# Gate and up of a feed-forward layer by Strassen's seven products, down in four rounds

### What is the reference?

```python
def swiglu_ffn(h, w_gate, w_up, w_down):
    hid = jax.nn.silu(jnp.einsum('bsd,df->bsf', h, w_gate)) * jnp.einsum('bsd,df->bsf', h, w_up)
    return jnp.einsum('bsf,fd->bsd', hid, w_down)

h = layer_norm(DEEPNORM_ALPHA * x + mix, ln1_g[l], ln1_b[l])
x = layer_norm(DEEPNORM_ALPHA * h + swiglu_ffn(h, w_gate[l], w_up[l], w_down[l]), ln2_g[l], ln2_b[l])
```

### What does the change do?

The first four blocks of gate and up are computed as before. The other 82 form 41 pairs; gate and up of a pair are two matrices in turn, 82 in all. Each is a 2x2 block product: the two groups of tokens, the two halves of the depth (16 blocks of channels each) and the two blocks of the pair. Seven products of half depth give it. The sums of the input (`XA`, `XB`, `XC`, and two in place) are built once, ten of 4x480 or 4x544 elements while the first matrix runs; the five sums of the weights (2048 elements each, three into `WS`, two in place in the slots) are built by VectorE for each matrix, one matrix ahead. All are rounded to bfloat16. VectorE puts the products together in float32 (`CT`), ScalarE takes two of them out of PSUM and makes the SiLU, and VectorE multiplies. The gated product goes to memory (`hd`) and comes back in four rounds of 24, 27, 27 and 8 blocks after all of gate and up.

```diff
-ROUNDS = (20, 20, 19, 19, 8)
+ROUNDS = (24, 27, 27, 8)
+NPAIR = (NFB - FIRST) // 2
+NMAT = 2 * NPAIR
@@ memory: tiles over one another
+        x11, x22, x21, x12 = (m.new(f"x{q}", [128, 16, G], BF16) for q in ("11", "22", "21", "12"))
+        self.XQ = [[x11, x12], [x21, x22]]
...
+        self.HT = [[(h22, 0), (h11, 0), (ha, 0)], [(h21, 0), (h12, 0), (hc, 0), (hb, 0)], [(ha, 0), (h11, 0), (h22, 0), (hb, 3)], [(hc, 0)]]
...
+    def xop(self, i):
+        x11, x22, x21, x12 = self.XQ[0][0], self.XQ[1][1], self.XQ[1][0], self.XQ[0][1]
+        return (x22, x11, self.XA, self.XB, self.XC, x12, x21)[i]
+    def wop(self, m, i):
+        f1, f2 = self.F["st", m, 0], self.F["st", m, 1]
+        if i < 3:
+            return self.WS[i][:, :]
+        f = (f2[0], f1[1], f1[0], f2[1])[i - 3]
+        return self.SL[f.slot][:, f.c0:f.c0 + 2048]
@@ TensorE, for each of the 82 matrices
+def pe_products(pe, k, S, m):
+    raw = k.F["st", m, 0] + k.F["st", m, 1]
+    for i in range(7):
+        key = ("sm", m, i)
+        pe_unit_free(pe, k, S, key)
+        if i < 5:
+            pe.wait_ge(*S.w_sum.at((m, i)))
+        else:
+            f = raw[(0, 3)[i - 5]]
+            pe.wait_ge(*S.slot_ld[f.slot][f.half].at(f))
+        if m == 0 and i >= 2:
+            pe.wait_ge(*S.x_sum.at(i))
+        w, x = k.wop(m, i), k.xop(i)
+        for c in range(k.NCH):
+            for kc in range(16):
+                mm = pe.matmul(k.unit(key, c), lhsT=w[:, kc * 128:(kc + 1) * 128], rhs=x[:, kc, c * k.CW:(c + 1) * k.CW],
+                               start=(kc == 0), stop=(kc == 15))
+        mm.then_inc(*S.c_mm.inc(("sp", m, i)))
@@ VectorE
+def dve_wadd(v, k, S, m, i):
...
+    if i < 3 and m:
+        v.wait_ge(*S.c_mm.at(("sp", m - 1, i)))
+    v.tensor_tensor(out=k.wop(m, i), in0=k.SL[fa.slot][:, fa.c0:fa.c0 + 2048], in1=k.SL[fb.slot][:, fb.c0:fb.c0 + 2048],
+                    op=op).then_inc(*S.w_sum.inc((m, i)))
+XPLAN = ([(4, 0), (4, 1), (5, 0)], [(5, 1), (5, 2)], [(5, 3), (6, 0)], [(6, 1), (6, 2)], [(6, 3)], [], [])
+WPLAN = ([], [], [], [0], [1], [2], [3, 4])
+def dve_products(v, k, S, m):
...
+    for i in range(7):
+        v.wait_ge(*S.c_mm.at(("sp", m, i)))
+        if i == 2:
+            v.wait_ge(*S.s_copy.at((m, 1)))
...
+            v.tensor_tensor(out=c11, in0=ps[2], in1=c12, op=ALU.subtract).then_inc(*S.comb_v.inc((m, "v")))
+            v.tensor_tensor(out=c22, in0=ps[2], in1=c21, op=ALU.subtract).then_inc(*S.comb_v.inc((m, "u")))
+        elif i == 3:
...
+            add(c22, c22, 3, "u6")
+        elif i == 4:
+            add(c11, c11, 4, "v7")
+        elif i == 5:
...
+            add(c22, c22, 5, "22")
+            add(c12, c12, 5, "12")
+            if up:
...
+                hid(1, 1, "22", s22, c22)
+                hid(0, 1, "12", s12, c12)
+        elif i == 6:
...
+            add(c11, c11, 6, "11")
+            add(c21, c21, 6, "21")
+            if up:
+                hid(0, 0, "11", s11, c11)
+                hid(1, 0, "21", s21, c21)
+        if m == 0:
+            for x in XPLAN[i]:
+                dve_xsum(v, k, S, *x)
+        if m + 1 < NMAT:
+            for w in WPLAN[i] if m == 0 else [i] if i < 5 else []:
+                dve_wadd(v, k, S, m + 1, w)
@@ TensorE, down
+    for m in range(NMAT):
+        pe_products(pe, k, S, m)
+    for r in range(NPAR):
...
+                        if dc == 0 and gi == 0 and c == 0 and fi % 4 == 0:
+                            pe.wait_ge(*S.h_ld(r, fi // 4).at(("h", r, fi)))
@@ TensorE, the mean ahead of the final down
-    pe.wait_ge(*S.c_ev.at(("u", 1 if f else 0, NFB - 1)))
+    for g, (f0, n0) in enumerate(k.hgroups(NPAR)):
+        pe.wait_ge(*S.h_ld(NPAR, g).at(("h", NPAR, f0)))
@@ SyncE's queue: the gated product out and in (groups of four blocks)
+    for m in range(1, NMAT - 1, 2):
+        sp_hp(sp, k, S, m)
+    sp.wait_ge(*S.hf_st.at(FIRST - 1))
+    for g, (f0, n) in enumerate(k.hgroups(0)):
+        if g % 2 == 0:
+            sp.wait_ge(*S.c_mm.at(("sp", NMAT - 1, g // 2)))
+        sp_hid(sp, k, S, 0, g)
+    sp_hp(sp, k, S, NMAT - 1)
...
     for n in range(3):
         sp_pin(sp, k, S, n)
+    for g in range(len(k.hgroups(1))):
+        sp_hid(sp, k, S, 1, g)
     for n in range(64 * NPAR):
...
+        if r == 1 and n % 64 == 0:
+            for g in range(len(k.hgroups(2))):
+                sp_hid(sp, k, S, 2, g)
+        if r == 2 and n % 64 == 0:
+            for g in range(len(k.hgroups(NPAR))):
+                sp_hid(sp, k, S, NPAR, g)
+        if r == 2 and gi and dc >= 2:
+            sp_fin(sp, k, S, 0, dc - 2)
```

More of the change, by code:

```diff
@@ new lines, in memory @@
+        self.XQ = [[x11, x12], [x21, x22]]
+        m = Mem(nc, tag + "c", xoff)
+        self.XC = m.new("xsc", [128, 16, G], BF16)
+        self.XB = m.new("xsb", [128, 16, G], BF16)
+        self.CT = [[m.new(f"ct{q}{i}", [128, G], F32) for i in range(4)] for q in range(2)]
+        self.XA = m.new("xsa", [128, 16, G], BF16)
+        assert m.cur == xoff + 128 * G
+        m = Mem(nc, tag + "f", xoff)
+        self.HF = m.new("hf", [128, FIRST, T], BF16)
+        m = Mem(nc, tag + "d", slot0 + 6 * 8192)
@@ new lines, in memory, with tiles @@
+        self.WS = [m.new(f"ws{i}", [128, 2048], BF16) for i in range(3)]
+        self.HP = [nc.alloc_sbuf_tensor_at(f"{tag}hp{i}", [128, T], BF16, offset=o) for i, o in enumerate((roff + 128 * G, m.cur))]
+        assert roff + 128 * G + 2 * T <= nc.sbuf_top and m.cur + 2 * T <= slot0 + 8 * 8192
+        def tiles(name, at):
+            return nc.alloc_sbuf_tensor_at(tag + name, [128, 8, T], BF16, offset=at)
+        q = 32 * G
+        ha, h11, h22 = tiles("ha", xoff + 3 * q), tiles("h11", roff), tiles("h22", roff + q)
@@ L302, in memory @@
-        m = Mem(nc, tag + "m", roff)
-        self.MH = [m.new(f"mh{i}", [128, 32, G], BF16) for i in range(2)]
-        self.WB = m.new("wb", [128, ROUNDS[-1]], F32)
+        assert kind or m.cur <= xoff + 2 * q
         m = Mem(nc, tag + "w", slot0 + WOS * 8192)
@@ L312, in memory @@
         assert m.cur <= slot0 + 8 * 8192
[L313 to L319, removed]
+        f0 = top - 128 * self.FIN[0]
+        f2 = top - 128 * self.FIN[2]
+        f1 = f2 - 128 * self.FIN[1]
+        assert f0 >= roff + 2 * q and f1 >= xoff + 2 * q + 4 * T
+        self.FACC = [nc.alloc_sbuf_tensor_at(f"{tag}facc{f}", [128, 32, self.FIN[f]], F32, offset=o) for f, o in enumerate((f0, f1, f2))]
         nt = max(self.FIN)
-        self.MEANB = m.new("meanb", [128, T], F32)
+        m = Mem(nc, tag + "g", xoff + q)
         self.FSQC = [m.new(f"fsqc{i}", [128, nt], F32) for i in range(3)]
@@ L324, in memory, with mh, hid, hgroups @@
         self.RSTD = m.new("rstd", [128, nt], F32)
+        assert m.cur <= xoff + q + 10 * T
+    def mh(self, gi, p):
+        return self.XQ[p // 16][gi][:, p % 16, :]
+    def hid(self, r, fi):
+        t, i = self.HT[r][fi // 8]
+        return t[:, i + fi % 8, :]
+    def hgroups(self, r):
+        n = len(self.rounds[r])
+        return [(f, min(4, n - f)) for f in range(0, n, 4)]
+    def xop(self, i):
[7 more added lines that the diff above has]
+        return self.SL[f.slot][:, f.c0:f.c0 + 2048]
     def pool_mul(self, f):
@@ L799, in units @@
                         self.pool.append(("ln_end", None))
-                        ring = Ring([5, 6, 7] + [ring.next() for _ in range(WOS)])
+                        ring = Ring([5] + [ring.next() for _ in range(WOS)])
                     take((q, gi, fb), pairs)
@@ L805, in units @@
             pin.clear()
[L806 to L816, removed]
-                    self.c_slot(("ws", n), W_DW + NPAN + n, ring, ("ws", n))
[L818 to L825, removed]
+        for m in range(NMAT):
+            fb, w = FIRST + m // 2 * 2, W_UP if m % 2 else W_GT
+            for q in range(2):
+                self.F["st", m, q] = self.load_slot(w + fb + q, ring)[1]
+            f1, f2 = self.F["st", m, 0], self.F["st", m, 1]
+            for f, i in ((f1[0], 5), (f1[1], 4), (f2[0], 3), (f2[1], 6)):
+                f.end = ("sp", m, i)
+            for i in range(7):
+                take(("sm", m, i), pairs)
@@ new lines, in units @@
+        last = NPAR - 1
+        order = [ring.next() for _ in range(6)]
+        ring = Ring(order[:4] + [6, 7] + order[4:])
+        for r in range(NPAR):
+            for dc in range(32):
+                if r == last and dc == 20:
+                    used = [ring.next() for _ in range(8)]
+                    tail_slots, ring = used[:5], Ring(used[5:])
+                if r == 0 and dc in (4, 5):
+                    self.pool.append(("st_end", dc))
+                self.c_panel(("dn", r, dc), W_DW + 32 * r + dc, 64 * len(self.rounds[r]), ring, ("dn", r, dc, 1))
+                if r == last and dc >= 24 and dc - 24 < 5:
+                    self.c_slot(("dn", self.rounds[NPAR][dc - 24]), W_DW + NPAN + dc - 24, Ring([tail_slots[dc - 24]]), ("fn", 2, 31))
+                for gi in range(2):
```

(122 more changed lines are left out.)

81 lines of the change are left out of this document (54 added, 27 removed).

### What did one profiled run look like?

The page is one execution under the profiler, slowest core; times in us unless marked ns, Lnnn a source line. Parts: engine busy times, 40 slices in busy tenths (PEclk is TensorE's granted clock), DMA queues, the critical chain, the costliest instruction groups (busy, mean ns, idle before and its releaser), DMA issues.

```text
span 5919.7 us, 112633 instructions; the slowest of 8 cores (5911.2 to 5919.7 us)
## 1 busy us (share of the span) xinstructions
PE 5708.2 (96%) x46725; PEld 4552.1 (77%) x46764; DVE 1826.5 (31%) x2655; ACT 818.4 (14%) x1920; POOL 646.4 (11%) x1119
## 2 busy tenths in 40 slices
PE   6999989999989989999999999999999999999997
PEld 4666566677778878888888888888888888888884
DVE  4999953336544500001100011100011100023118
ACT  0001133346413410000000000000000000000006
POOL 1000000000211110001100001000001000011026
PEclk9999999999999999999999999999999999999998
DMA  7535354453899974448844448844458844369755
GB/s 130 107 69 106 64 116 90 85 103 98 188 182 213 211 146 71 72 72 193 192 79 79 79 79 193 193 79 79 79 101 197 166 72 72 61 141 203 152 106 170
DMA packets 318257, 723.48 MB, mean 122 GB/s; under 512 B 34736, under 2 KB 105392, under 8 KB 317744
## 3 DMA queue, kind: packets, MB, share of 16 engines
q0 software_dynamic: 141696, 456.19, 46.0%
q1 hardware_dynamic: 155824, 248.84, 12.8%
q10 hardware_dynamic: 20224, 11.15, 0.7%
HBM read 1029.57 MB, written 133.69 MB: 197 GB/s over the span
## 4 chain that ended last, share of the span: by engine, by line
PE 90%; DMA 3%; issue 2%; DVE 2%; ACT 1%; another core or an unknown queue 0%; ACTq 0%; POOL 0%; SPq 0%; DVEq 0%; POOLq 0%
PE ps L1686 42%; PE ps L1759 20%; PE ps L1033 19%; PE ps L1673 6%; PE ps L1772 2%; DMA ammh<-mts 1%; PE ps L1447 1%; DMA hres<-awres 1%; DMA axt<-xto 1%; PE ps L1406 1%; DVE ap1a L1155 1%; DMA asl<-wst 0%; PE ps L1432 0%; DMA mts<-alms 0%
## 5 line engine op out<-in xcount | busy, mean ns | idle before, releaser
L1686 PE MATMUL ps<-ammh,asl 128*128 128x272 bf16 x22016 | 2555.4, 280 | 26.5 <-ACT ammh L2021 20.3
L1686 PEld LDWEIGHTS ps<-ammh,asl 128*128 128x128 bf16 x22016 | 2155.7, 98 | 425.4 <-issue 27.0
L1759 PE MATMUL ps<-ahhid,asl 128*128 128x272 bf16 x9984 | 1157.1, 279 | 0.0
L1759 PEld LDWEIGHTS ps<-ahhid,asl 128*128 128x128 bf16 x9984 | 976.9, 98 | 179.6
L1033 PE MATMUL ps<-axt,asl 128*128 128x363 bf16 (+1 forms) x6144 | 983.9, 322 | 68.8 <-DMA axt<-xto 47.3
L1194 POOL DMA_DIRECT2D asl<-wst x936 | 496.1, 537 | 5041.1 <-PE ps L1686 2322.6
L1033 PEld LDWEIGHTS ps<-axt,asl 128*128 128x128 bf16 x6144 | 602.1, 99 | 420.7 <-issue 86.1
L1920 DVE TENSOR_TENSOR ahhid<-aesqg,ps 128x544 bf16<-128x544 f32 x168 | 121.2, 721 | 2326.6 <-PE ps L1686 2326.6
L1155 DVE SCALAR_TENSOR_TENSOR ap1a<-ap1cc,acst,ap1a 128x1088 f32<-128x1088 f32 x464 | 593.5, 1357 | 18.5 <-ACT ap1a L1165 16.3
L2038 ACT ACTIVATE aesqg<-ps 128x544 f32<-128x544 f32 x168 | 104.7, 623 | 3530.6 <-PE ps L1686 3530.6
L1967 DVE TENSOR_TENSOR ahpin<-ahpin,ps 128x544 f32<-128x544 f32 x256 | 184.6, 721 | 933.4 <-PE ps L1759 840.5
(11 more groups left out here) (146 smaller groups left out, 2011.1 us busy)
## 6 DMA issues: line engine op xcount, KB each, us to landing
asl<-wst POOLq DMA_DIRECT2D x680, 512.0 KB, 8.1
ahpin<-hres SPq DMA_DIRECT2D x256, 272.0 KB, 6.9
hres<-ahpin SPq DMA_DIRECT2D x256, 272.0 KB, 5.7
asl<-wst POOLq DMA_DIRECT2D x128, 320.0 KB, 6.6
asl<-wst POOLq DMA_DIRECT2D x128, 304.0 KB, 6.8
hres<-awres SPq DMA_DIRECT2D x64, 272.0 KB, 9.6
axt<-xto POOLq DMA_DIRECT2D x16, 544.0 KB, 43.9
ap2xresp<-xto POOLq DMA_DIRECT2D x32, 272.0 KB, 4.6
```

Source lines behind the costliest of these rows:

```text
L1686: m = pe.matmul(k.unit(key, c), lhsT=k.SL[s][:, kc * 128:(kc + 1) * 128], rhs=k.MH[gi][:, kc, c * k.CW:(c + 1) * k.CW], start=(kc == 0), s ...
L1759: m = pe.matmul(k.unit(key, c), lhsT=k.SL[s][:, fi * 128:(fi + 1) * 128], rhs=k.HID[:, fi, t0:t0 + k.CW], start=(fi == 0), stop=(fi == len ...
```

### What were the times without the change?

| | before |
|---|---|
| time, median of 3 runs | 5926.25 us (5925.52 to 6011.31) |
| profiled execution: its own span, slowest core | 5919.7 us (cores 5911.2 to 5919.7) |
| TensorE matmul busy | 5708.2 us, 96% |
| VectorE busy | 1826.5 us, 31% |
| ScalarE busy | 818.4 us, 14% |
| GpSimd busy | 646.4 us, 11% |
| chain that ended last, TensorE's share | 90%: gate and up (L1686) 42%, down (L1759) 20% |
| granted TensorE clock, median of either die | 0.984 |
| memory read, written | 1029.57 MB, 133.69 MB |

### What was expected?

The prediction took TensorE to bound the kernel where the change acts and summed 5926 - 266 (fewer matmuls) + 10 (first matrix) + 8 (first reload) + 5 (last partial sum) = 5683, near 5685 us; range 5655 to 5745.

### What happened to the run time?

Faster: a run takes 3.0% less time than it did.

| | before | changed |
|---|---|---|
| time, median | 5927.09 us of 4 runs (5925.52 to 6011.31) | 5751.85 us of 4 runs (5743.23 to 6211.97) |
| ratio | | 0.970, 95% interval 0.9678 to 0.9722 |
| profiled execution, slowest core | 5919.7 us | 5741.4 us |
| odd cores (1, 3, 5, 7) | 5916.1, 5918.4, 5911.3, 5919.4 | 5739.4, 5730.9, 5741.4, 5730.9 |
| even cores (0, 2, 4, 6) | 5915.3, 5916.9, 5911.2, 5919.7 | 5654.1, 5630.7, 5653.0, 5649.9 |

The kernel is 3.0% faster, and the odd cores now set the end.

A forecast was written before the change was run, and what follows sets the result against it.

The forecast's parts named there:

- What bounds the kernel, and the gain: Gate, up and down: TensorE has no idle time on core 7; 1312 fewer matmuls save an odd core 266 us.
- the odd cores would set the end: Even cores lose 305 us, odd cores 266 us from the same span before, so odd cores finish last.
- a weight sum at 2.3 us: Gate and up: VectorE needs an estimated 2.3 us for each weight sum of 2048 elements, about 1.05 ns an element.
- the four fifths forecast: Gate and up, odd core: a matrix costs VectorE 16.7 or 19.3 us beside 22.7 us of TensorE, so it fits.
- the 10 us of waiting forecast for the first matrix: First matrix: ten input sums bring VectorE to 38 us, so TensorE waits about 10 us, once.
- the rival, a weight sum of 4.4 us: Gate and up: bf16 operands make VectorE the limit at 28.5 us a matrix, kernel about 6140 us; chance of slower 0.03.
- The first reload: Before down: 5.9 MB of gated product (18 us) and two weight panels (9 us) within 19.5 us, 8 us of waiting.
- Later reloads hide: Down's later rounds: reloading the gated product costs no time; nothing was added to the sum for it.
- The last partial sum: End of down: no longer covered by gate and up, it costs some 5 us.

### Why was the prediction right in direction and wrong in size?

The direction and the source of the gain held, the size did not: 5685 us were predicted (5655 to 5745) and 5751.85 measured, with the gain 175 us where 241 were forecast. The range was left by 7 us.

- **What bounds the kernel, and the gain.** The prediction took TensorE for the bound, and 1312 matmuls of 0.203 us fewer on an odd core for 266 us. That was right: the products took 1862 us beside 2126 before, and with an eighth product added the same stretch grew by 267 us. This is the main cause of the measured outcome. That the odd cores would set the end was right too (5731 to 5741 us, even cores 5631 to 5654).
- **VectorE.** It put a weight sum at 2.3 us, from rows of float32 operands. It took 1.22 us. The Trainium skill, in "VectorE: DVE Perf Modes", section "The perf-mode tier table", gives 1224 ns for a `tensor_tensor` of 2048 bfloat16 elements in SBUF and 2293 ns in float32; this trace agrees with the first. So VectorE was busy 964 of 1820 us in the products, half instead of the four fifths forecast, and the 10 us of waiting forecast for the first matrix, whose input sums are made while it runs, were 2.4. An error that cost nothing, and the rival, a weight sum of 4.4 us that would have made VectorE the limit, did not come.
- **The first reload.** The gated product, stored to memory, must come back before down starts. Forecast 8 us of waiting for it and for two weight panels, measured 5.8 on core 5, all of it for the gated product.
- **"Later reloads hide".** This is the step that failed: the reloads of the gated product for down's later rounds were put at nothing, with no reason given. In down VectorE adds the product in PSUM to a residual block, which SyncE loads and stores. TensorE waited 48.8 us on this sum on core 5, in two stops of 16 and 30 us and small ones. By bytes a reload of 6.6 MB fits in a round of more than 300 us. But one burst of seven loads holds SyncE for 34 to 47 us, and the residual's loads and stores, which SyncE issues too, stand still. With the loads spread over the round, down took 1048 us instead of 1086, on the mean of the odd cores, and both stops were gone; with the burst issued by ScalarE it took 1061 and the longest stop was 3.7 us. The prediction left out as well that the change moves the row sums for the last mean into down's first round: 8 MB of weight panels, where the DMA engines were 0.94 busy at 199 GB/s, and eight reductions of 4.41 us on VectorE, a row that it had read. With the row sums a round later, and the reload untouched, the second stop all but went and down took 1049 us; with both mended the residual was never waited for and down took 1033. The two causes act together, and neither alone has the whole. Whether the panels' bytes or VectorE's reductions count in the row sums stays open.
- **The last partial sum.** VectorE finishes it behind down, where gate and up covered it before. Forecast 5 us, measured 13.4 on core 5 (11.0 to 13.4 on the four). The mechanism was right, the term too small. It was not tried separately, and why it varies is open: with the row sums a round later and the reload spread it was 4.4 and 4.6 us on two cores and 11.4 and 13.6 on the others.
- **Left out of the sum.** Behind a stop TensorE runs slower for a while: the granted clock was 0.69 over the 50 us around the long one, and matmuls behind the waits took 7.6 us longer in all. And the stages ahead of the products ended some 15 us later on core 5 than before; in other executions of kernels that are the same there they ended up to 20 us earlier (2618.3 against 2638.6 us), so this is not put down to the change.
- **Luck.** With both causes mended the kernel took 5689.5 and 5695.9 us, beside the 5685 forecast. That the sum comes so near is in part chance: on the core that ended last there, the wait at the first matrix (3.1 us) had been put 7 us too high and the last partial sum (11.4 us) 6 us too low.

### What carries over to other kernels?

Bytes over bandwidth says whether a transfer fits, not whether its issue does: where one queue also carries a short round trip (a load, an add, a store) that frees PSUM, a burst of megabytes in it stops that loop for the time of its issue, so spread it, one piece for every few round trips, or give it another queue (here 37 and 25 us off down). When a long computation is pulled together ahead of another, ask what its slack had carried: here gate and up had covered the row sums and the last partial sum, and both came to lie in stretches that had no room. Doing the saved work again (an eighth product) prices the gain and the cost of a change apart in one run.

### What did the runs show of the hardware that was not expected?

- A residual transfer of 240 KB was issued in 0.32 us, but behind loads in flight an issue can take many us: of seven loads issued together on core 5 the first two, of 960 KB, took 1.4 us, and the next four 29.1 us on SyncE and 27.6 us on ScalarE. The holding stays with the queue that issues: with the burst on ScalarE's queue, and ScalarE held 9.55 us by its last load, SyncE's own issues took 0.32 to 0.74 us. The Trainium skill, in "DMA: Bandwidth & Descriptors", section "Rules for kernel authors", says that spreading transfers over the engines that issue them does not add bandwidth and only saves issue time; these runs agree as far as they go: with the burst moved to ScalarE's queue the stop of 30 us was gone, and down still took 12 us longer than with the loads spread over the round.
- The weight sum in place in the slots ran as fast as the one into its own buffer (1218 and 1226 ns).
- TensorE's clock falls in a stop. Core 5 behind the 30 us (start, length, line; in brackets the idle time before):

```profile
4939.71 5.33 PE L1851 MATMUL ps<-bh,bsl 128*128 128x480 bf16 x16 [29.96 <-DVE bipin L2145]
...
4940.46 0.15 PEld L1851 LDWEIGHTS ps<-bh,bsl 128*128 128x128 bf16 x1 [0.25 <-issue]
4940.86 0.15 PEld L1851 LDWEIGHTS ps<-bh,bsl 128*128 128x128 bf16 x1 [0.25 <-issue]
```

  The granted clock of the 50 us around it was 0.69. The 16 matmuls of 480 columns took 5.33 us where 16 take 3.40; weight loads came every 0.40 us, twice the 0.203 of full speed, which is the 1.2 GHz level.
